# Two weight blocks worked together at the MLP entries, modulation blocks one place ahead, and an earlier scaling of output weights

**Trace summary.** How to read it: one execution, slowest core, us unless ns; L and a number is a source line. 1 busy time by engine, 2 the same in 40 slices (tenths; PEclk the granted TensorE clock), 3 DMA queues, 4 the chain that set the end, 5 groups by cost and what they waited for, 6 DMA issues and landing times.

```text
span 1342.3 us, 21996 instructions; the slowest of 8 cores (1334.5 to 1342.3 us)
## 1 busy us (share of the span) xinstructions
PE 1230.5 (92%) x7570; PEld 643.5 (48%) x7570; DVE 738.1 (55%) x1257; ACT 551.9 (41%) x829; POOL 154.9 (12%) x248
## 2 busy tenths in 40 slices
PE   2678789999999999997999999998999999999997
PEld 1234367654444444443455656555444444444445
DVE  3356233347566556663575546373664666655646
ACT  1477789846311221112464645454562111121133
POOL 3144100000000000000003232323000000000000
PEclk9978989999999999998999999999999999999998
DMA  9941823503551444556311313223234331331104
GB/s 175 231 84 32 142 48 64 94 3 70 123 94 33 67 71 83 87 102 103 55 32 21 91 41 71 67 46 75 51 64 85 73 63 33 62 62 33 32 16 173
DMA packets 20700, 99.19 MB, mean 74 GB/s; under 512 B 3184, under 2 KB 6256, under 8 KB 10992
## 3 DMA queue, kind: packets, MB, share of 16 engines
q0 software_dynamic: 11696, 75.01, 32.2%
q1 hardware_dynamic: 8896, 22.77, 5.0%
HBM read 161.24 MB, written 11.53 MB: 129 GB/s over the span
## 4 chain that ended last, share of the span: by engine, by line
PE 78%; DVE 7%; DMA 6%; ACT 5%; issue 4%; POOL 0%; DVEq 0%; ACTq 0%; SPq 0%; POOLq 0%
PE ps L296 77%; DMA xT<-xin 2%; ACT arena L307 2%; DVE tmr L311 2%; DVE arena L311 2%; DMA wsl<-wqkv 2%; PE ps L299 1%; DMA nkT<-arena 1%; ACT hT L307 1%; DVE xT L320 1%; DMA wsl<-w 1%; DVE rsr L311 1%; ACT rsr L307 1%; DVE arena L320 1%; DVE smallt L826 0%
## 5 line engine op out<-in xcount | busy, mean ns | idle before, releaser
L296 PE MATMUL ps<-hT,wsl 128*128 128x512 bf16 x2544 | 578.8, 382 | 14.9 <-ACT hT L307 7.0
L307 ACT ACTIVATE arena<-ps 128x512 f32<-128x512 f32 (+1 forms) x328 | 249.3, 772 | 484.9 <-PE ps L296 462.4
L296 PE MATMUL ps<-arena,wsl 128*128 128x512 bf16 (+1 forms) x1920 | 408.4, 369 | 8.3 <-DMA wsl<-w 4.8
L296 PEld LDWEIGHTS ps<-hT,wsl 128*128 128x128 bf16 x2544 | 247.7, 98 | 306.8 <-issue 29.0
L320 DVE SCALAR_TENSOR_TENSOR xT<-ps,modT,xT 128x512 f32<-128x512 f32 (+1 forms) x392 | 284.4, 737 | 103.4 <-PE ps L296 81.2
L296 PEld LDWEIGHTS ps<-arena,wsl 128*128 128x128 bf16 x1920 | 184.5, 99 | 203.5 <-issue 14.2
L311 DVE TENSOR_TENSOR arena<-arena 128x512 bf16<-128x512 f32 x192 | 132.7, 692 | 206.3 <-ACT arena L307 204.4
L296 PE MATMUL ps<-arena 128*128 128x129 bf16 (+2 forms) x1296 | 145.3, 260 | 19.8 <-ACT arena L307 8.9
L296 PEld LDWEIGHTS ps<-arena 128*128 128x128 bf16 x1296 | 94.9, 99 | 51.9 <-issue 27.5
L296 PE MATMUL ps<-scT,wsl 128*128 128x2 bf16 x768 | 99.6, 165 | 19.8 <-DMA wsl<-w_mod 17.4
L307 ACT ACTIVATE hT<-xT 128x512 bf16<-128x512 f32 (+1 forms) x98 | 56.3, 589 | 91.4 <-DVE xT L320 81.2
(11 more groups left out here) (92 smaller groups left out, 663.3 us busy)
## 6 DMA issues: line engine op xcount, KB each, us to landing
wsl<-w POOLq DMA_DIRECT2D x32, 1024.0 KB, 9.8
wsl<-w_mod POOLq DMA_DIRECT2D x24, 1024.0 KB, 10.6
wsl<-wr POOLq DMA_DIRECT2D x8, 1024.0 KB, 9.7
xT<-xin SPq DMA_DIRECT2D x3, 2048.0 KB, 19.6
yT<-xT SPq DMA_DIRECT2D x8, 512.0 KB, 3.3
wsl<-wqkv POOLq DMA_DIRECT2D x3, 1024.0 KB, 24.5
ns<-rsr SPq DMA_DIRECT2D x11, 256.0 KB, 4.9
wsl<-wo POOLq DMA_DIRECT2D x2, 1024.0 KB, 9.7
```

Of the source, the lines that this page charges most:

```text
L296: return S.op("pe", lambda: nc.tensor.matmul(out, lhsT, rhs, start=start, stop=stop), r, w, inc)
L307: return S.op("act", lambda: nc.scalar.activation(out=out, in_=in_, func=func, **kw), r, w)
```

**Old kernel.**

| | before |
|---|---|
| time, median of 3 runs | 1350.31 us |
| profiled execution, own time | 1343.92 us |
| its span, slowest of 8 cores | 1342.3 us |
| TensorE matmul busy | 1230.5 us (92%) |
| VectorE busy | 738.1 us (55%) |
| ScalarE busy | 551.9 us (41%) |
| share of TensorE in the chain that ended last | 78% |
| mean granted clock of the slowest core | 0.977 |

**Task.**

```
m = silu(cond) @ w_mod[i] + b_mod[i]           # 1024 x 6144 a layer: shift, scale, gate, twice
h = modulate(rms_norm(x, g[i,0]), m[0], m[1])
x = x + m[2] * mixer(h)                        # layer 0 attention, layer 1 retention
h = modulate(rms_norm(x, g[i,1]), m[3], m[4])
x = x + m[5] * (square(relu(h @ w1[i])) @ w2[i])   # 1024 -> 4096 -> 1024
# retention's end: out = (silu(g) * (o * gn_w)) @ w_o ; here gn_w is multiplied into w_o's rows
```

**Change tried.** There are three parts, and one note on what stood there before.

- At both MLP entries a new `w1_entry` works w1 blocks 0 and 1 together: tiles 0 and 1 of block 0, tiles 0 and 1 of block 1, then tile 2 of both. The pieces of the third tile's norm follow the groups from the second one on, and the first two extras are queued from within (at places 17 and 22 of the sequence). The two w1 blocks are created ahead of the two modulation blocks. The drain after the entry stays in the second layer only.
- Before, block 0 was worked in order of its three tiles with `head_tail` mixed in from the first group on, and the other blocks by `proj_ws`.
- The remaining extras follow from `g = 0` on, not from `g = 1` on. In the first layer the last group of modulation blocks so stands after w1 block 6, and not after w1 block 7.
- In retention's output projection the first four row scalings, `prep(0)`, stand at place T0 - 5.0 in place of T0 - 1.0.

```diff
@@ w1_step @@
+            def start():
+                ensure(blk)
+                units[g] = [M["h1_ring"].next() for _ in range(3)]
+
+            def grp(oc, t):
+                bk = bank_ring.next()
+                sv = v8(wsl[:, blk.slot, :])
+                for kc in range(8):
+                    mm(ps[:, bk, :], sv[:, kc, oc * 128:(oc + 1) * 128], hT[:, kc, tsl(t)], kc == 0, kc == 7, [blk.buf, b_hT[kc][t]], [b_ps[bk]],
+                       inc=(kc == 7))
+                    if tiny_q and kc < 7:
+                        tiny_q.pop(0)()
+                r = M["rt_ring"].next()
+                u = units[g][t]
+                act(M["rt"][:, r, :], ps[:, bk, :], AF.Relu, [b_ps[bk]], [M["b_rt"][r]])
+                tt(M["h1"][:, u, oc, :], M["rt"][:, r, :], M["rt"][:, r, :], ALU.mult, [M["b_rt"][r]], [M["b_h1"][u]])
+
             def f():
-...
-                for p_ in mix([lambda oc=oc, t=t: grp(oc, t) for t in range(3) for oc in range(4)], head_tail, 0):
-                    p_()
-                release(blk)
-            return blk, f
+                start()
+                for oc in range(4):
+                    for t in range(3):
+                        grp(oc, t)
+                release(blk)
+            f.start = start; f.grp = grp; f.release = lambda: release(blk)
+            return blk, f
+
+        def w1_entry():
+            fs = [w1_step(g)[1] for g in range(2)]
+
+            def f():
+                seq = []
+                for ts_ in ((0, 1), (2,)):
+                    for g in range(2):
+                        for t in ts_:
+                            for oc in range(4):
+                                def one(g=g, t=t, oc=oc):
+                                    if t == 0 and oc == 0:
+                                        fs[g].start()
+                                    fs[g].grp(oc, t)
+                                seq.append(one)
+                        if ts_ == (2,):
+                            seq.append(fs[g].release)
+                seq = mix(seq, head_tail, 1)
+                seq[22:22] = ents[1]
+                seq[17:17] = ents[0]
+                for p_ in seq:
                     p_()
-                release(blk)
-            return blk, f
+            ents = [emits(ex.pop(0)) if ex else [] for _ in range(2)]
+            return f
@@ mlp_steps @@
-        steps.append(w1_step(0)[1]); pop_extra(); pop_extra()
-        steps.append(w1_step(1)[1])
-        steps.append(drain)
+        steps.append(w1_entry())
+        if l == 1:
+            steps.append(drain)
         for g in range(6):
             steps.append(w2_step(g)[1])
             steps.append(w1_step(g + 2)[1])
-            if g >= 1:
-                pop_extra()
+            pop_extra()
@@ ret_out_steps @@
-        items.append((T0 - 1.0, 1, prep(0))); items.append((T0 - 0.5, 1, prep(1)))
+        items.append((T0 - 5.0, 1, prep(0))); items.append((T0 - 0.5, 1, prep(1)))
```

More of the change, by code:

```diff
@@ L903, in w1_step @@
             blk = wblk(d_w1[l, g])
-            def f():
[L906 to L924, removed]
-                for p_ in mix([lambda oc=oc, t=t: grp(oc, t) for t in range(3) for oc in range(4)], head_tail, 0):
-                    p_()
-                release(blk)
@@ L957, in pop_extra, with emits @@
                 grp_ = ex.pop(0)
[L958 to L962, removed]
-        steps.append(w1_step(0)[1]); pop_extra(); pop_extra()
-        steps.append(w1_step(1)[1])
-        steps.append(drain)
+                steps.extend(emits(grp_))
+        def emits(grp_):
+            return [e_ if callable(e_) else mod_blk(e_[0], e_[1], spread=True) for e_ in (grp_ if isinstance(grp_, list) else [grp_])]
+        steps.append(w1_entry())
+        if l == 1:
+            steps.append(drain)
         for g in range(6):
```

**After the run.** New time over old: 0.9841, so faster.

| | before | after |
|---|---|---|
| time, median | 1349.14 us (4 runs) | 1327.28 us (4 runs) |
| ratio after/before | | 0.9841, 95% interval 0.9819 to 0.9863 |
| span of the profiled execution, slowest core | 1342.3 us | 1325.6 us |
| TensorE matmul busy | 1230.5 us | 1221.3 us |
| share of TensorE in the chain that ended last | 78% | 79% |

One of the four runs on either side was slower (1475.27 and 1522.87 us); all ratios, and all times from here on, leave such runs out. The three others have a mean of 1348.6 us before and 1327.1 us after: the kernel became 21.4 us faster, 1.6%, with an interval of 18.5 to 24.4 us. The forecast was 1331 us, 19 us less than before, with a range of 1322 to 1341.

What follows compares the result with a forecast made beforehand. TensorE was taken to set the time, busy for 92% of the span. Gains of 5.8 + 10 + 3.5 + 1 less 1 us were summed to 19 us, from 1350.3 to 1331 us, range 1322 to 1341.

Steps and rivals of the forecast that it cites:

- the end of the first MLP: Last two modulation blocks and last output blocks: one place earlier saves 8.5 us, and about 1.5 us more of clock.
- the matmuls that nothing carries: First MLP's end: 64 tiny modulation matmuls, estimated at 1.5 us when riding between large ones; part of the 8.5 us.
- the late slots: First MLP's end: the last output blocks get their slots late; part of the same 8.5 us, not sized separately.
- The entries: Both MLP entries: waits of 2.2 and 1.9 us for the third tile's norm go, plus 1.7 us of clock; 5.8 us.
- The step with the clock: Second MLP entry: the pause was followed by a slower clock, 27 matmuls in 7.81 us against 6.12; 1.7 us.
- The scaling: Start of retention's output projection: four scalings done earlier save 3.5 us, plus 1 us of clock, less 1 us lost.
- 3.5 us of waits: Retention's output projection: TensorE stands 2.33 and 1.16 us for scalings; the first group should end some 3.5 us sooner.
- 1 us of clock: Behind the scaling waits: half clock, 0.50 for 4 us, costs 2 us, of which 1 us is counted as gain.
- 1 us lost: Retention: four early scalings sit among its VectorE work and cost 1 us.
- The strongest way to slower: Both MLP entries: first output block lands late, TensorE stalls some 10 us at each; other gains lost too, about 1358 us.

**Why the prediction was right.**

The change removes waits from TensorE, which sets the time, and the gain of 21.4 us (ratio 0.9841, 0.9819 to 0.9863) comes from its three parts: modulation blocks ("extras") one place earlier, two w1 blocks worked together at the MLP entries, and four row scalings earlier. With one part undone at a time the kernel came back to 1336.4 us (extras), 1332.3 us (entries) and 1329.9 us (scaling). By their ratios to the kernel before, 0.9915, 0.9887 and 0.9872, against the changed kernel's 0.9841, they cost 10.0, 6.2 and 4.2 us, each with an interval of some 4 us either way. The traces are finer: from a common mark, the end of the attention output projection, to the end, the median core takes 995.9 us in the changed kernel and 1005.6, 1001.9 and 999.6 us with a part undone. That gives 9.7, 6.0 and 3.7 us, together 19.4, beside 18.9 for the whole change (1014.8 before). So the parts add up, and none hides behind another. Some 1.3 of the 3.7 us isn't the scaling's: in that run six of eight cores had a slower clock near the kernel's end, behind a wait that every kernel has.

**The main cause** is the end of the first MLP, and there one late load. Weights load in program order through a ring of four slots, each load when a slot comes free. Before, two modulation blocks stood in the ring behind the last w1 block and ahead of the last two output blocks. The last output block therefore got its slot only when the last w1 block was done, at 626.95 us, and could be used at 637.16. TensorE had the 64 small modulation matmuls and four large ones to do meanwhile, and stood 4.82 us for the load on that core (2.6 to 5.1 us by core), with half clock behind it. One place earlier, that load is issued at 608.71 us and nothing waits for it. With the extras alone put back, the stage from the first MLP's entry to retention's output projection grew from 535.6 to 545.5 us, 9.9 us, and the wait for the last output block was back (2.6 to 5.6 us by core).

The prediction said 10 us (8.5 of time and 1.5 of clock), from both the matmuls that nothing carries and the late slots. What it left open is which of the two matters. With the two blocks loaded early but worked in one go, the stage grew by 3.1 us only and no load was waited for. So the missing ride alone is worth 3.1 us. The remaining 6.8 us are not the whole price of the late load. The two costs overlap, and from the rows of the kernel before I estimate that the late load alone would cost nearly all of the 9.9 us (10.75 us from the last w1 block's end to the use of the last output block, less 0.9 us for four large matmuls). No run shows the late load alone. The 3.1 us aren't matmul time saved by riding either: 32 small matmuls take about 0.8 us in one go, and a block that rides lengthens a pair of MLP blocks by 0.8 us (41.4 to 42.3 us in the traces). They are the wait of 1.37 us between the two blocks for the shared bank, and the slower clock behind it.

**The entries.** The prediction said that waits of 2.2 and 1.9 us for the third tile's norm go, and 1.7 us of slower clock behind the second, 5.8 us in all. The entries became 2.5 and 3.9 us shorter at the median core, 6.4 us, and with the old entries alone the median core lost 6.0 us. The sum held. The step with the clock was read from one core and taken for a property of the second entry. Over the eight cores of the kernel before, the slower clock followed the first pause on three and the second on five: 49.0 us in place of 47.3, and 48.7 in place of 47.0. Both pauses cost about 1.7 us more where it did, and neither always. On clock states, the Trainium skill ("TensorE: Matmul & The Clock Gate", Part 1, "What's actually happening") lists two for this gate, half and full rate, and says that the state follows from how busy the engine has recently been. The trace agrees with the two states: single stretches have granted clocks of 0.50 and 1.00. But 27 matmuls took 7.8 us on one core and 6.1 us on another behind the same work and the same pause of 2.2 us, so what the engine did before doesn't by itself tell which state a core was in.

**The scaling.** The forecast was 3.5 us of waits, 1 us of clock, and 1 us lost where the early scalings crowd retention: net 3.5. Measured: 3.2 us at the median core, and 2.5 us when the scaling alone was put back. The net was right, partly by luck, since its terms were mis-sized in both directions. On the slowest cores the waits for scaled rows fell from 3.5 to 1.5 us, but a new wait of 1.27 us for a normalised retention output took most of that back, which leaves 0.7 us. The clock gave more than forecast: the 16 matmuls behind the second wait (four, four and eight) took 5.9 us at half clock before, from 934.36 to 940.24, and 3.0 us at full clock after, 2.9 us in place of the 1 us that was counted. The lost time was smaller: from retention's first rotary step to its last matmuls ahead of the projection the time went from 238.3 to 238.5 us, so the early scalings cost 0.2 us and not 1.

**What the forecast missed.** Its sum was 19 us, against 21.4 measured; as the interval reaches down to 18.5 us, that difference is within the noise. The traces show 18.9 us at the median core and 20.1 us by the slowest cores. The difference of these two is the spread of the eight cores from that common mark on, 4.3 us before and 0.2 us after, which the forecast, made from one core, had no term for. Most of that spread came with the late load and its half clock (3.6 us with the extras alone put back), less with the pauses at the entries (2.0 us with the entries alone put back). With the scaling alone put back it was 1.4 us, nearly all of it from the slower clock near the kernel's end. Where the remaining 1.3 us lie is open in part. The timed runs of the kernel before (1347.4 to 1350.3 us) were 3.5 to 6.4 us longer than its profiled one (1343.9 us). In six more timed runs of that kernel, made beside the partly undone ones, the slowest core took 1344.7 to 1347.0 us against 1342.3 in the profile, while the median core took 1339.3 to 1342.0 us against 1340.3. So mainly the slowest core had lost less than usual in the profile; these runs have no trace that says at which place.

**The strongest way to slower** didn't come about: four blocks do hold all slots at each entry, and the first output block is loaded only when the first modulation block is done. It was issued at 360.64 us and first used at 373.70 us. Four loads in that stretch took 9.1 to 15.0 us, median 10.7. So there was room, but of some 2 us, and a load of 15 us would have been waited for. The 1358 us that the prediction gave this case doesn't follow from its terms: two stalls of 10 us with all gains lost would be 1370 us.

**What to carry to other kernels.**

Where weights come through a short ring of slots in program order, ask of every optional piece of work (here the next layer's modulation) not only whether something can carry its instructions but which load stands behind it in the ring. Here the dear place was the last one before a stage change: 9.9 us for two blocks. Two costs that lie under one wait overlap, so undoing one of them doesn't tell the price of the other. Put the groups that need the latest input last, across two blocks if one is too short. In this kernel a pause of TensorE of 2 us cost up to 3.7 us, since it could bring 1.7 us of slower matmuls. Read the clock on all eight cores before you call it a property of a place, because the slowest core sets the metric.

**What was not expected of the hardware.**

The clock fell behind pauses as short as 1.4 to 2.3 us of a TensorE that had been busy until then, on some cores and not on others, with no pattern that the runs show. Behind the same 2.2 us it fell on three of eight cores in the kernel before and on five with the old entries put back. Behind a wait of 1.45 us near the kernel's end it fell on none of eight in three kernels and on two, three and six in the others, where 48 matmuls took 6.9 to 7.1 us in place of 5.4. Behind the 1.37 us wait between two runs of tiny matmuls the granted clock was 0.60 in the next 2.4 us.
